# A decoder block whose 60 weight chunks are multiplied as plain float32, in column groups, with a ring of 16 chunks

### What does this kernel compute?

```python
def reference(x, meta_tokens, mix_norm_g, w_in, pool_w, ...):
    h = jnp.concatenate([meta, x], axis=1)            # 16 + 256 tokens of 2048
    hn = rms_norm(h, mix_norm_g[l])
    proj = hn @ w_in[l]                               # 2048 -> 3072: xp, xa, xg of 1024 each
    pooled = causal_multiscale_pool(xp ...)           # windows 2, 4, 8, 16
    ya = jnp.einsum("btgc,gcd->btgd", pooled, pool_w[l]) * pool_scale[l]
    cv = causal_depthwise_conv(xa * sigmoid(xg), conv_dw_w[l], conv_dw_b[l])   # 31 taps
    cv = silu(layer_norm(cv, ...))
    yb = cv @ conv_pw_w[l] + conv_pw_b[l]             # 1024 -> 1024
    h = h + jnp.concatenate([ya, yb], axis=-1) @ w_out[l]                      # 2048 -> 2048
    xn = rms_norm(h, ffn_norm_g[l])
    q = (xn @ wq).reshape(B, T, 8, 2, 128)            # 2048 -> 2048
    s = jnp.einsum("bthpd,hpnd->bthpn", q, keys)      # two sets of 128 keys for each head
    # the best 16 of 128 x 128 experts per head: two top-16, then the top-16 of their 256 sums
    hidden = jnp.einsum("rd,rhkd->rhk", xn, down[expert_idx])
    out = jnp.einsum("rhk,rhkd->rd", gate * gelu(hidden), up[expert_idx])
    return rms_norm(h + out, final_norm_g)[:, n_meta:]
```

### What does the change do?

All 60 chunks are multiplied as float32 straight from the ring. `high`, `low`, their semaphores, the buffers `wh` and `wl`, and the split stationary operands (`xs`, `act_s`, `mix_s`, `q_s`) go away. The piece k of a chunk writes its own group of rows of the PSUM bank (and so of columns of TensorE's array): two groups of 64 for "in", four groups of 32 for the rest. The folds that used to add the products of rounded value and remainder now add these groups. The ring grows from 13 to 16 buffers. `own_x` writes to all four groups.

```diff
-RING = 13
-SPLIT = 3
-DIRECT = (1, 5, 9, 13, 17, 18, 21, 22, 29, 34, 36, 40, 42, 47, 49, 54, 55, 56, 57)
+RING = 16
...
-        def products(c, bank, stationary, full, k0):
-
-            rows, last = full.shape[2], ORDER[c][2] == LAST_ROW[ORDER[c][0]]
-            if c in DIRECT:
-                wait_loaded(pe, c)
-                for k in range(4):
-                    m = matmul(ps[0:rows, bank, :], full[:, k0 + k, :], ring[c % RING][:, k * COLS:(k + 1) * COLS],
-                               start=False, stop=False)
-            else:
-                n = splits(c)
-                pe.wait_ge(low_ready, n + 1)
-                for k in range(4):
-                    cols = slice(k * COLS, (k + 1) * COLS)
-                    matmul(ps[0:2 * rows, bank, :], stationary[:, k0 + k, :], wh[:, n % SPLIT, cols],
-                           start=(ORDER[c][2] == 0 and k == 0), stop=False)
-                    m = matmul(ps[0:2 * rows, bank, :], stationary[:, k0 + k, :], wl[c % RING][:, cols],
-                               start=False, stop=(last and k == 3))
+        def products(c, bank, stationary, k0):
+
+            matrix, _, r = ORDER[c]
+            width = stationary.shape[2]
+            wait_loaded(pe, c)
+            for k in range(4):
+                part = k * width % P
+                m = matmul(ps[part:part + width, bank, :], stationary[:, k0 + k, :],
+                           ring[c % RING][:, k * COLS:(k + 1) * COLS], start=(r == 0 and k * width < P),
+                           stop=(r == LAST_ROW[matrix] and (k + 1) * width + P > 4 * width))
             m.then_inc(chunk_used, 1)
...
-                matmul(ps[2 * OWN:3 * OWN, B_OUT + m, j * P:(j + 1) * P], hT[:, 4 * m + j, OWN:SPAN], ident[:],
-                       start=True, stop=True).then_inc(x_ready, 1)
+                matmul(ps[j * OWN:(j + 1) * OWN, B_OUT + m, j * P:(j + 1) * P], hT[:, 4 * m + j, OWN:SPAN], ident[:],
+                       start=False, stop=False).then_inc(x_ready, 1)
...
-        def low(c):
-            if c in DIRECT:
-                return
-            n = splits(c)
-            dve.wait_ge(high_ready, n + 1)
-            slot = c % RING
-            v_.tensor_tensor(wl[slot][:, :], ring[slot][:, :], wh[:, n % SPLIT, :].bitcast(F32),
-                             ALU.subtract).then_inc(low_ready, 1)
...
-        def high(c):
-            if c in DIRECT:
-                return
-            n = splits(c)
-            wait_loaded(act, c)
-            if n >= SPLIT:
-
-                act.wait_ge(chunk_used, SPLIT_CHUNKS[n - SPLIT] + 1)
-            nc.scalar.activation(wh[:, n % SPLIT, :], ring[c % RING][:, :], ACT.Copy).then_inc(high_ready, 1)
...
-            nc.scalar.activation(y_q[:, m % 2, :], ps[0:2 * OWN, B_WQ[m], :], ACT.Copy,
-                                 scale=rstd3[0:2 * OWN]).then_inc(q_kept, 1)
+            nc.scalar.activation(y_q[:, m % 2, :], ps[:, B_WQ[m], :], ACT.Copy, scale=rstd3).then_inc(q_kept, 1)
...
             if g == 0:
-                for c in range(WQ1, CHUNKS):
-                    high(c)
-                    if c == WQ1 + 1:
-                        exponentials(0)
+                exponentials(0)
...
         route(0)
-        for c in range(WQ1, CHUNKS):
-            low(c)
```

More of the change, by code:

```diff
@@ L7 @@
 F32 = mybir.dt.float32
-F32R = mybir.dt.float32r
 U32 = mybir.dt.uint32
@@ L50 @@
 WQ1 = AT["wq", 2, 0]
-RING = 13
-SPLIT = 3
-DIRECT = (1, 5, 9, 13, 17, 18, 21, 22, 29, 34, 36, 40, 42, 47, 49, 54, 55, 56, 57)
+RING = 16
 LAST_ROW = {"in": 3, "out": 3, "pw": 1, "wq": 3}
-assert all(0 < ORDER[c][2] < LAST_ROW[ORDER[c][0]] for c in DIRECT)
 BLOCKS = 2
@@ L86 @@
 B_FINAL = 0
-def splits(c):
-    return c - sum(d < c for d in DIRECT)
-SPLIT_CHUNKS = [c for c in range(CHUNKS) if c not in DIRECT]
 GATHERS = [(0, 0)] + [x for i in range(1, TILES) for x in ((0, i), (1, i - 1))] + [(1, TILES - 1)]
@@ L122, in place @@
         return at(name, shape, dt, offset), offset
[L124 to L131, removed]
+    ring = [place(f"ring{slot}", [P, CHUNK])[0] for slot in range(RING)]
+    xrep, o_xrep = place("xrep", [P, D])
     hg, o_hg = place("hg", [P, KD, SPAN])
@@ L134, in bass_hymba_peer_block @@
     y_out, o_y_out = place("y_out", [P, D])
-    grep, _ = place("grep", [P, D])
+    grep, o_grep = place("grep", [P, D])
     keys, _ = place("keys", [P, 2 * HEADS, NKEYS])
@@ L148, in bass_hymba_peer_block @@
     pooled, _ = place("pooled", [P, CT, OWN])
-    y_pw, _ = place("y_pw", [2 * OWN, PW_GROUPS, COLS])
+    y_pw, _ = place("y_pw", [P, PW_GROUPS, COLS])
     mix, _ = place("mix", [P, KD, OWN])
-    mix_s, _ = place("mix_s", [P, KD, 2 * OWN], F32R)
     vec, _ = place("vec", [P, V_COLS])
@@ L163, in bass_hymba_peer_block @@
     h1 = at("h1", [P, D], F32, o_hg)
-    xrep = at("xrep", [P, D], F32, o_xs)
     grow = at("grow", [1, D], F32, o_prod)
@@ L168, in bass_hymba_peer_block @@
     top[0], kept = o_mid, top[0]
-    q_s, _ = place("q_s", [P, KD, 2 * OWN], F32R)
     xg, _ = place("xg", [P, KD, OWN])
-    y_q, _ = place("y_q", [2 * OWN, 2, COLS])
+    y_q, _ = place("y_q", [P, 2, COLS])
     qT, _ = place("qT", [P, 2, 4, OWN])
@@ L196, in bass_hymba_peer_block @@
     spread, _ = place("spread", [P, 2, OWN])
-    fg = at("fg", [1, D], F32, o_wh + 8 * CHUNK)
+    fg = at("fg", [1, D], F32, o_grep)
     fg_rep = at("fg_rep", [OWN, D], F32, o_y_out)
-    out_sb = at("out_sb", [OWN, D], F32, o_wh)
-    junk2 = at("junk2", [OWN, D], F32, o_wh + 4 * CHUNK)
+    out_sb = at("out_sb", [OWN, D], F32, o_mid)
+    assert o_pool - o_mid >= 4 * D
+    junk2 = at("junk2", [OWN, D], F32, o_xrep)
     rstd1, rstd3, ssq3 = small[:, 0:1], small[:, 1:2], small[:, 4:8]
@@ L222, in bass_hymba_peer_block @@
                                                        sem("fold_ready"))
-    high_ready, low_ready, chunk_used = sem("high_ready"), sem("low_ready"), sem("chunk_used")
+    chunk_used = sem("chunk_used")
     sq_sum_ready = sem("sq_sum_ready")
     sq_ready, ssq1_done, var1, std1, rs1 = sem("sq_ready"), sem("ssq1_done"), sem("var1"), sem("std1"), sem("rs1")
-    hg_ready, xs_high, xs_low = sem("hg_ready"), sem("xs_high"), sem("xs_low")
+    hg_ready = sem("hg_ready")
     gain_ps, gain_kept = sem("gain_ps"), sem("gain_kept")
@@ L235, in bass_hymba_peer_block @@
     var2, std2, rs2, ln_ready, silu_ready = sem("var2"), sem("std2"), sem("rs2"), sem("ln_ready"), sem("silu_ready")
-    act_high, act_low = sem("act_high"), sem("act_low")
     xp_ready, pool_step, pooled_ready, pool_done = (sem("xp_ready"), sem("pool_step"), sem("pooled_ready"),
                                                     sem("pool_done"))
-    pw_kept, pw_folded, mix_ready, mix_high, mix_low = (sem("pw_kept"), sem("pw_folded"), sem("mix_ready"),
-                                                        sem("mix_high"), sem("mix_low"))
+    pw_kept, pw_folded, mix_ready = sem("pw_kept"), sem("pw_folded"), sem("mix_ready")
     x_ready = sem("x_ready")
@@ L244, in bass_hymba_peer_block @@
                                                    sem("h1_T"))
-    xg_ready, q_high, q_low = sem("xg_ready"), sem("q_high"), sem("q_low")
+    xg_ready = sem("xg_ready")
     sum3, var3, std3, rs3, xrep_step = sem("sum3"), sem("var3"), sem("std3"), sem("rs3"), sem("xrep_step")
@@ L292, in _ @@
                 sp.dma_start(keys[:], keys_d).then_inc(s_keys, 16)
-        sp.wait_ge(chunk_used, CHUNKS)
+        sp.wait_ge(xrep_step, 1)
         sp.dma_start(fg[:], fg_d).then_inc(s_fg, 16)
@@ L353, in _ @@
     def _(act):
-        act.wait_ge(hg_ready, 1)
-        nc.scalar.activation(xs[:, :, 0:SPAN], hg[:], ACT.Copy).then_inc(xs_high, 1)
-        def high(c):
-            if c in DIRECT:
-                return
-            n = splits(c)
-            wait_loaded(act, c)
-            if n >= SPLIT:
-                act.wait_ge(chunk_used, SPLIT_CHUNKS[n - SPLIT] + 1)
-            nc.scalar.activation(wh[:, n % SPLIT, :], ring[c % RING][:, :], ACT.Copy).then_inc(high_ready, 1)
         def keep_in(n):
             act.wait_ge(chunk_used, 4 * n + 4)
+            if n == 0:
+                act.wait_ge(rs1, 1)
             if n >= 2:
@@ L393, in keep_pw @@
             act.wait_ge(chunk_used, AT["pw", n, 1] + 1)
-            nc.scalar.activation(y_pw[:, n, :], ps[0:2 * OWN, B_PW + n, :], ACT.Copy).then_inc(pw_kept, 1)
+            nc.scalar.activation(y_pw[:, n, :], ps[:, B_PW + n, :], ACT.Copy).then_inc(pw_kept, 1)
         def keep_out(m):
@@ L398, in keep_out @@
             act.wait_ge(chunk_used, AT["out", m, 3] + 1)
-            nc.scalar.activation(y_out[0:3 * OWN, m * COLS:(m + 1) * COLS], ps[0:3 * OWN, B_OUT + m, :],
+            nc.scalar.activation(y_out[:, m * COLS:(m + 1) * COLS], ps[:, B_OUT + m, :],
                                  ACT.Copy).then_inc(out_kept, 1)
@@ L427, in exponentials @@
             nc.scalar.activation(exps[:], exps[:], ACT.Exp, accum_out=exp_sum).then_inc(exps_ready, 1)
-        high(0)
+        act.wait_ge(s_hT, 16)
```

(148 more changed lines are left out.)

14 lines of the change are left out of this document (removed).

### What did one profiled run look like?

How to read it: one execution, slowest core, us unless ns; L and a number is a source line. 1 busy time by engine, 2 the same in 40 slices (tenths; PEclk the granted TensorE clock), 3 DMA queues, 4 the chain that set the end, 5 groups by cost and what they waited for, 6 DMA issues and landing times.

```text
span 427.5 us, 3481 instructions; the slowest of 8 cores (417.0 to 427.5 us)
## 1 busy us (share of the span) xinstructions
PE 327.4 (77%) x1010; PEld 133.3 (31%) x1010; DVE 232.8 (54%) x279; ACT 127.9 (30%) x162; POOL 107.2 (25%) x95
## 2 busy tenths in 40 slices
PE   0599977987987999988099956999466667676584
PEld 0355545435763543424042411222011111111110
DVE  1846479783554565863980287475433434443443
ACT  2546733433357545673510311200000000000004
POOL 0000000030500000000184315688634244365000
PEclk9996999995598999999579996999998889889998
DMA  7999999999999999999079999999999999999991
GB/s 193 323 341 330 336 340 330 311 338 335 332 330 324 330 329 331 332 333 320 22 222 321 340 340 340 331 343 338 341 319 333 322 335 338 335 342 340 334 347 53
DMA packets 18902, 133.32 MB, mean 312 GB/s; under 512 B 2178, under 2 KB 2306, under 8 KB 3010
## 3 DMA queue, kind: packets, MB, share of 16 engines
q1 hardware_dynamic: 9316, 65.98, 46.8%
q0 software_dynamic: 9568, 67.11, 46.5%
HBM read 132.83 MB, written 0.26 MB: 311 GB/s over the span
## 4 chain that ended last, share of the span: by engine, by line
PE 43%; DMA 35%; DVE 7%; issue 5%; ACT 4%; SPq 2%; POOL 1%; ACTq 0%; DVEq 0%; POOLq 0%
DMA ring<-in_up,index 24%; PE ps L745 11%; DMA ring<-in_weights 10%; PE ps L554 9%; PE ps L561 8%; PE ps L563 7%; SPq L284 2%; DVE wl L776 2%; ACT wh L365 2%; PE ps L594 1%; DVE ring L1012 1%; PE ps L611 1%; PE ps L545 1%; PE ps L586 1%; PE ps L736 1%
## 5 line engine op out<-in xcount | busy, mean ns | idle before, releaser
L745 PE MATMUL ps<-ring,spread 128*32 128x512 f32 x256 | 125.0, 641 | 47.8 <-DMA ring<-in_up,index 39.5
L776 DVE TENSOR_TENSOR wl<-ring,wh 128x2048 fp32r<-128x2048 f32 x41 | 93.3, 2288 | 31.1 <-ACT wh L365 31.1
L1012 DVE SCALAR_TENSOR_TENSOR ring<-ring,xrep 128x2048 f32<-128x2048 f32 x32 | 73.4, 2292 | 60.7 <-DMA ring<-in_down,index 60.5
L347 POOL DMA_INDIRECT ring<-in_down,index x32 | 53.2, 1662 | 149.8 <-DVE index L989 94.6
L365 ACT ACTIVATE wh<-ring 128x2048 fp32r<-128x2048 f32 x41 | 77.5, 1905 | 37.3 <-DMA ring<-in_weights 24.0
L745 PEld LDWEIGHTS ps<-ring,spread 128*32 128x32 f32 x256 | 28.1, 117 | 144.4 <-issue 144.3
L520 ACT ACTIVATE gelu<-hidden 128x1 f32<-128x1 f32 x32 | 6.5, 202 | 148.7 <-DVE ring L1012 148.7
L561 PE MATMUL ps<-wh,xs 128*128 128x512 f32 x64 | 28.4, 444 | 22.3 <-DVE wl L776 22.3
L347 POOL DMA_INDIRECT ring<-in_up,index x30 | 32.5, 1085 | 26.2 <-DVE ring L1012 15.6
L1017 DVE TENSOR_SCALAR spread<-fold,gelu,gate 128x32 f32<-128x32 f32 x32 | 10.2, 318 | 41.5 <-ACT gelu L520 30.0
L554 PE MATMUL ps<-ring,hg 128*64 128x512 f32 x64 | 30.8, 632 | 0.0
(11 more groups left out here) (152 smaller groups left out, 268.4 us busy)
## 6 DMA issues: line engine op xcount, KB each, us to landing
ring<-in_weights SPq DMA_DIRECT2D x60, 1024.0 KB, 26.3
pool_w<-in_pool_w SPq DMA_DIRECT2D x1, 1024.0 KB, 32.8
keys<-in_keys SPq DMA_DIRECT2D x1, 1024.0 KB, 25.2
ring<-in_up,index POOLq DMA_INDIRECT x38, 31.0
hT<-in_hT SPq DMA_DIRECT2D x1, 512.0 KB, 5.0
ring<-in_down,index POOLq DMA_INDIRECT x32, 28.0
out<-out_sb SPq DMA_DIRECT2D x2, 128.0 KB, 2.1
vec<-in_vec SPq DMA_DIRECT2D x1, 160.0 KB, 5.0
```

The costliest lines, as they stand in the source:

```text
L347: nc.gpsimd.indirect_dma_start(rows[:, :], None, up_d if is_up else down_d, bass.IndirectOffsetOnAxis(ap=index[:, i:i + 1], axis=0)).then_ ...
L745: m = matmul(ps[0:OWN, B_UP + b, :], spread[:, i % 2, :], ring[up_load(i) % RING][:, b * COLS:(b + 1) * COLS], start=False, stop=(i == TIL ...
L776: v_.tensor_tensor(wl[slot][:, :], ring[slot][:, :], wh[:, n % SPLIT, :].bitcast(F32), ALU.subtract).then_inc(low_ready, 1)
L1012: v_.scalar_tensor_tensor(out=rows, in0=rows, scalar=1.0, in1=xrep[:], op0=ALU.mult, op1=ALU.mult, accum_out=hidden[:, i:i + 1]).then_inc( ...
```

### What were the times without the change?

| what | value |
|---|---|
| time, median of 3 runs | 434.43 us (426.84, 434.43, 434.55) |
| the profiled execution: its time / span of the slowest core | 429.53 us / 427.5 us |
| spans of the eight cores | 417.0 to 427.5 us |
| busy: PE, DVE, ACT, POOL | 77%, 54%, 30%, 25% of the span |
| DMA share of the 16 engines, 20 to 60 us / 60 to 140 / 140 to 170 / 170 to 200 / 220 to 240 / 240 to 400 | 1.00 / 1.00 / 0.98 / 1.00 / 0.99 / 0.99 |
| bytes moved, mean rate over the span | 133.32 MB, 312 GB/s |
| rate from 20 to 60 us, and from 300 to 400 us | 335 and 334 GB/s |
| last products of the "wq" chunks of block 0 end, their fold (L636) begins | 198.6 us |
| last landing of a gather that the chain of waits names; end of the span | 414.2 us; 427.5 us |

### What happened to the run time?

Run time went down by 2.1%.

| what | before | after |
|---|---|---|
| time, median of 10 runs in alternation on one chip | 434.49 us (426.84 to 437.59) | 419.78 us (417.06 to 420.57) |
| ratio of like runs, 95% interval | | 0.9794 (0.9758 to 0.9829) |
| the profiled execution: its time / span | 429.53 / 427.5 us | 421.58 / 419.2 us |
| busy: PE, DVE, ACT, POOL | 77, 54, 30, 25% | 69, 33, 12, 23% |
| TensorE's waits for VectorE's remainder (L776) ahead of L561 | 37.0 us | none |

Six of the ten times of before (434.43 us and more) are slow runs, over 1.5% above the fastest; the ratio leaves them out, so it is not 419.78 / 434.49. The kernel became faster, by 1.7 to 2.4% on this chip, so the interval lies on both sides of 2%. On another chip, in a later comparison, the same two kernels took 425.08 and 412.41 us, ratio 0.9719 (0.9645 to 0.9793).

A forecast was written before the change was run, and what follows sets the result against it. The prediction took the DMA engines to bound the kernel except for one hole at 200 to 220 us. 427.5 - 13.4 us for the closed hole, with the tail unchanged, gave 414 us of span, about 415 us of time, range 409 to 421.

The forecast's parts named there:

- The bound: Whole kernel: DMA engines bound it, share 0.98 to 1.00 from 20 to 200 us and from 220 us almost to the end.
- that one hole: Between last weights and first gathers, 200 to 220 us: DMA share 0.30 and 0.36, 13.4 us lost, which the change closes.
- The overlap: Weight matmuls in different column groups run together: a float32 chunk takes about 1.8 us in two, 0.9 to 1.5 in four.
- The rounding and subtracting: Removed work, 77.5 us on ScalarE and 93.3 us on VectorE: none of it bounds the end by itself.
- The first gather: After chunk 52 of 60 lands near 173 us: gathers start near 190 us instead of 212.3, ahead of the last weights.
- The size: Whole kernel: 427.5 - 13.4 = 414 us of span, about 415 us of time; chance 0.77 for faster by over 2%.
- the same 13 us behind the last landing: End of the kernel: the work left after the last load lands stays at 13 us, as before the change.
- The base: Starting figure of the sum: a span of 427.5 us before the change, giving about 415 us of time.
- The other side: Weight matmuls: column groups don't overlap, a chunk costs 3.62 us, first index some 15 us later, about 442 us; slower: 0.06.

### Why was the prediction right in its mechanism and too large in its size?

**Main cause.** The measured gain comes from the DMA engines' idle time between the last weights and the first expert gathers, which the change closed: the DMA share in 200 to 210 and 210 to 220 us went from 0.30 and 0.36 to 0.99 and 0.99. Of the 13.4 us that the slowest core had lost there, 8.3 us reached the span. It closed because matmuls in different column groups of TensorE's array run side by side, so that a float32 chunk costs 1.07 us (four groups) or 1.94 us (two groups) instead of 3.62 us, against 3.1 us for its load. With all weight matmuls put in one column group (and the copies cut to its rows), and all else as changed, the kernel took 455.6 us, 7.4% more than the kernel before on the same chip (424.8 us), where the changed kernel takes 2.8% less (412.4 against 425.1 us on another chip).

**The bound.** The prediction had the kernel bound by DMA but for that one hole. Right on the other chips: in the changed kernel, in one that keeps a part of the overlap (two runs) and in one that has none, 0.5, 6.5, 9.0 and 44.1 us of DMA time were lost there, and span less loss was 409.5, 409.9, 407.5 and 409.1 us.

**The overlap.** It was read from the trace of before, where a float32 chunk with eight further instructions to other rows in its midst took no longer than one without. It gave 1.8 us for two groups and 0.9 to 1.5 us for four. Right at full clock; measured 1.94 and 1.07 us. In the stretches where the granted clock was 0.50, which the prediction did not have, four groups took 1.94 us too, still less than the load.

**The rounding and subtracting.** The prediction gave the 77.5 us of ScalarE and 93.3 us of VectorE no worth of their own. Their end alone is not enough, as the kernel without overlap shows (7.4% slower). TensorE did wait 37.0 us for remainders before, but 15.5 us of this stood at the start (where the changed kernel waits 11.2 us for its first load) and 11.6 us behind the products of the first index list; 9.9 us lay between. A kernel that had overlap mainly between neighbouring chunks, and no splits, was 1.0 and 1.2% faster than before (ratios 0.9897 and 0.9877), although its TensorE was at work for 82% of the span against 77%. What the end of the splitting is worth beside the overlap was not isolated.

**The first gather** was set near 190 us and came at 198.4 us. The last chunk that the first index list needs landed at 180.4 us, not 173 (why was not looked into), so its products were done at 182.3 us instead of 175, and from there to the gather it took 16.1 us, not 13.7: the granted clock was 0.50 from 170 to 190 us, and each of the two folds took 1.9 us instead of 1.0. This cost nothing, since the weights kept the DMA engines busy until the gathers came.

**The size: the step that failed.** The forecast took 13.4 us for the hole and "the same 13 us behind the last landing". The first term held: the matmuls behind the last landing that the chain of waits names began at 400.9 instead of 414.2 us, 13.3 us earlier. The second did not: 18.3 us were left from there instead of 13.3, with three `up` tiles still to multiply (12.1 us) instead of two (7.0 us). So the span fell by 8.3 us, to 419.2 us, where 414 was forecast. Beside this, 13.4 us was the hole of the slowest core, and the time is that of whichever core is slowest afterwards. The eight cores had lost 6.0 to 14.0 us, 9.9 us on average, and their spans fell by 6.0 us on average; two that had lost 6.0 and 6.5 us gained nothing in the profiled runs (417.0 to 418.9 us, and 419.2 to 419.2 us). A small part is the rate: each core got 334 to 335 GB/s from 230 to 400 us, where it was 336 to 338 (on average 334.5 against 337.0); over 170 us this makes about 1.3 us, an estimate. Whether the rate fell because all cores now gather at once was not tested.

On another chip the slowest core of the changed kernel had the forecast tail of 13.3 us, and the kernel was 12.7 us faster than the kernel before. And the kernel before had three tiles left on two of its faster cores (10.5 and 12.2 us). So the longer tail does not come with the change in every case. A ring of 13 in place of 16 (gathers land 32 us after their issue, not 40) and a queue cut to 8 loads near the end (21 us) did not shorten the time: 413.4 and 412.5 us on one chip, where the changed kernel did not run, and the cut queue 413.0 beside 412.4 us of the changed kernel on another. Of the 5.0 us, about 3.5 are the third tile and about 1.5 the half clock under the first of the three, by an estimate: at the 3.5 us a tile that the two took before, three would take 10.6 us and not 12.1. What leaves a third tile behind the last landing on some cores stays open.

**The base, a second slip.** 415 us stood beside a median of 434.4 us for the kernel before, a fall of 4.5%, though the sum itself was 13.4 of 427.5 us, 3.1%. The sum came from the profiled execution (429.5 us), and only the 3.1% was argued. Measured: 2.1% (1.7 to 2.4%) on the first chip, 2.8% (2.1 to 3.6%) on another.

**The other side.** Without overlap the prediction expected about 442 us; such a kernel took 455.6 us. It took the first index list to come 15 us later than before; the first gather came 27.3 us later (239.6 us on another chip, against 212.3), and the DMA engines lost 44.1 us. The way was right and its price too low.

### What carries over to other kernels?

When the moving operand streams past a stationary operand of 64 or 32 columns, give neighbouring matmuls different column groups (different rows of the PSUM bank) and sum the groups in a fold that is needed anyway: with four groups a full float32 chunk took 1.07 us where the two rounded passes took 2.07 us (148.59 to 150.66 us of the kernel before), with two groups about the same (1.94 us), and the rounding and subtracting on two other engines goes away. Where a kernel is bound by DMA with one hole in it, the hole is the most that closing it can give; read it on each core, and read the tail on each core too: here the hole was 14.0 us on the slowest core and 9.9 us on average, and the spans fell by 8.3 us (slowest) and 6.0 us (average). And give a saving in per cent of the execution that it was read from.

### What did the runs show of the hardware that was not expected?

- Matmuls of neighbouring instructions overlap when their column groups differ, even where they belong to different chunks and banks: with one group for each chunk, two float32 chunks interleaved (starts at 162.36, 162.78 and 162.81 us), and chunks took 2.2 and 2.9 us instead of 3.39. A comparison "without overlap" must put all of them in one group.
- The faster TensorE was through with its chunks, the more it idled and the lower its clock: with column groups it idled between loads and the granted clock stood at 0.50 from 170 to 190 and from 200 to 220 us (1.2 of 2.4 GHz); with all weight matmuls in one group, and TensorE busy for 9.4 us or more of every 10, it was 1.00 from 180 to 260 us. The half clock made a chunk 1.94 instead of 1.07 us, still under its load. TensorE at half clock was no loss here while it waited for loads. A tile of expert rows, though, took 5.29 us in a stretch with half clock and 3.59 us at full, against the 3.1 us in which 1 MB arrives.
- The Trainium skill, page "TensorEngine Tiling (Array Packing)", section "PSUM Bottleneck", warns that after a fourfold speedup the copies out of PSUM may become the bottleneck. No run here shows that: the copies were as wide as before or wider (128 rows for all four matrices, where they were 128 for "in" and 64 to 96 for the rest), and ScalarE, which does them, was busy for 12% of the span.
- Chips differ: a core got 330 to 335 GB/s from 10 to 190 us in the first pair of profiles, and 338 to 340 GB/s in the changed kernel's profile on another chip, where it took 412.4 instead of 419.8 us.
